# Gate and value projections woven into the attention heads of a two-block transformer kernel

**Profile.** One profiled execution on the slowest core, in us unless ns is written; L12 is line 12 of the kernel. 1 busy time (PEld: TensorE's weight loads), 2 busy tenths in 40 slices (PEclk: granted clock), 3 DMA queues, 4 the chain that ended last, 5 costly groups with the idle time before them and its releaser, 6 DMA issues.

```text
span 2193.0 us, 24742 instructions
## 1 busy us (share of the span) xinstructions
PE 2015.1 (92%) x9742; PEld 1672.9 (76%) x9742; DVE 1555.6 (71%) x1938; ACT 997.4 (45%) x1164; POOL 198.8 (9%) x264
## 2 busy tenths in 40 slices
PE   6999889999998999989979998688999899988996
PEld 5989669787877877768868886567888688777885
DVE  4577674678666787759767777877877787766444
ACT  4444454454444676533343434564333443344442
POOL 1000000000000000001011110260111121000000
PEclk9999889999999999989989999799999899989998
DMA  7566435546654998867648874105987598535550
GB/s 281 191 209 227 135 109 189 186 144 226 214 162 161 332 346 310 282 209 264 198 162 280 278 245 146 42 20 189 317 291 248 197 319 291 192 100 170 192 184 27
DMA packets 252051, 453.03 MB, mean 207 GB/s; under 512 B 11872, under 2 KB 141152, under 8 KB 251936
## 3 DMA queue, kind: packets, MB, share of 16 engines
q1 hardware_dynamic: 224848, 359.17, 48.4%
q0 software_dynamic: 26400, 90.12, 12.4%
q10 hardware_dynamic: 688, 2.16, 0.3%
HBM read 450.35 MB, written 1.05 MB: 206 GB/s over the span
## 4 chain that ended last, share of the span: by engine, by line
PE 80%; DVE 12%; ACT 5%; issue 2%; POOL 1%; DMA 0%; ACTq 0%; DVEq 0%
PE bank L2129 30%; PE bank L2156 14%; PE bank L478 13%; PE bank L537 5%; PE bank L1760 5%; PE bank L1783 3%; DVE lo L269 3%; ACT hi L260 2%; PE bank L2011 1%; PE bank L2140 1%; POOL work L932 1%; PE bank L345 1%; DVE bn L1175 1%; PE bank L1658 1%; DVE work L1269 1%
## 5 line engine op out<-in xcount | busy, mean ns | idle before, releaser
L269 DVE TENSOR_TENSOR lo<-raw,hi 128x2048 fp32r<-128x2048 f32 x330 | 751.8, 2286 | 322.0 <-ACT hi L260 320.1
L260 ACT ACTIVATE hi<-raw 128x2048 fp32r<-128x2048 f32 x330 | 627.9, 1910 | 324.0 <-PE bank L2156 167.5
L2129 PE MATMUL bank<-hi,xt_hi 128*128 128x512 f32 x1008 | 404.3, 401 | 9.6 <-DVE xt_lo L404 9.6
L2129 PE MATMUL bank<-hi,xt_lo 128*128 128x512 f32 x1008 | 396.9, 394 | 0.0
L2129 PE MATMUL bank<-lo,xt_hi 128*128 128x512 f32 x1008 | 396.6, 393 | 0.0
L2129 PEld LDWEIGHTS bank<-hi,xt_hi 128*128 128x128 f32 x1008 | 192.0, 190 | 49.8 <-issue 11.4
L2129 PEld LDWEIGHTS bank<-hi,xt_lo 128*128 128x128 f32 x1008 | 191.7, 190 | 41.7
L2129 PEld LDWEIGHTS bank<-lo,xt_hi 128*128 128x128 f32 x1008 | 192.3, 191 | 38.9 <-issue 0.2
L2156 PE MATMUL bank<-hi,ht_hi 128*128 128x512 f32 x504 | 165.4, 402 | 6.0 <-DVE ht_lo L2215 6.0
L2156 PE MATMUL bank<-hi,ht_lo 128*128 128x512 f32 x504 | 161.3, 394 | 0.0
L2156 PE MATMUL bank<-lo,ht_hi 128*128 128x512 f32 x504 | 160.8, 393 | 0.0
(11 more groups left out here) (388 smaller groups left out, 3293.5 us busy)
## 6 DMA issues: line engine op xcount, KB each, us to landing
raw<-in_ffn_wi SPq DMA_DIRECT2D x220, 512.0 KB, 5.0
raw<-in_w SPq DMA_DIRECT2D x68, 1024.0 KB, 6.5
raw<-in_ffn_wo SPq DMA_DIRECT2D x55, 1024.0 KB, 5.0
raw<-in_w_in SPq DMA_DIRECT2D x40, 1024.0 KB, 5.1
spare<-in_mod_w POOLq DMA_DIRECT2D x76, 512.0 KB, 5.9
b<-in_mod_w POOLq DMA_DIRECT2D x68, 512.0 KB, 5.2
raw<-in_w SPq DMA_DIRECT2D x32, 512.0 KB, 5.0
raw<-in_w_branch SPq DMA_DIRECT2D x12, 1024.0 KB, 5.0
```

What stands on the lines that cost most here:

```text
L260: s.then_inc(s.e.activation(self.m["hi"][:, n % SPLIT_SLOTS, 0:used], self.raw(n)[:, 0:used], ACT.Copy), "act_hi", ("hi", n))
L269: s.then_inc(s.e.tensor_tensor(self.m["lo"][:, n % SPLIT_SLOTS, 0:used], self.raw(n)[:, 0:used], self.m["hi"][:, n % SPLIT_SLOTS, 0:used]. ...
L2129: last = s.e.matmul(ps[:], a[:, kk, tok], b[:, j, :], start=(kk == 0 and p == 0), stop=(kk == KD - 1 and p == 2))
```

**Old kernel.**

| what | value |
|---|---|
| median of three runs | 2193.94 us |
| the profiled execution's own time | 2194.81 us |
| its span in the profile | 2193.0 us |
| PE, DVE, ACT busy | 92%, 71%, 45% of the span |
| mean granted clock of TensorE | 0.952 |
| chain that ended last, by engine | PE 80%, DVE 12%, ACT 5% |

**Task.**

```python
proj = x @ w_in[l]                                   # x is 256 x 1024
da_q, da_k, da_v, r_q, r_k, r_v, r_g, m_q, gate_logits = jnp.split(proj, SPLIT_POINTS, axis=-1)
# differential attention: 8 heads, two softmaxes each, blocks of 128 queries
s = jnp.einsum('bqhcd,bkhcd->bhcqk', q_blk, kf) * scale
s = s - slopes[None, :, None, None, None] * dist[None, None, None]
s = jnp.where(dist[None, None, None] >= 0, s, -jnp.inf)
p = jax.nn.softmax(s, axis=-1)
a = p[:, :, 0] - lam * p[:, :, 1]
o = jnp.einsum('bhqk,bkhe->bqhe', a, vf)
...
o = o * lax.rsqrt(jnp.mean(jnp.square(o), axis=-1, keepdims=True) + EPS) * norm_g
...
gates = jax.nn.sigmoid(gate_logits + b_gate[l]).reshape(B, S, N_BRANCH, D)
branch_d = jnp.einsum('bsnc,ncd->bsnd', jnp.stack([y_da, y_ret, y_mem], axis=2), w_branch[l])
merged = jnp.sum(gates * branch_d, axis=2)
```

**Modification.** It lets a product with `late=True` take three steps for a chunk of 512 columns where it took two, with the evacuation in the third and VectorE's splits one piece less ahead; the gates and the retention's values use it. Gate 2 is stepped between the memory heads, gate 0 and the retention's values between the differential heads, silu follows them around the norm and the turn, and gate 1 is stepped between the retention's heads. Buffers move so that this is possible. Within the differential heads the two maps' scores lie in neighbouring banks and are read by one instruction, and the first softmax's reciprocal is applied when the unit is written out, no longer to the weights.

```diff
 class Rows(Stage):
-    def __init__(self, k, name, lhs, weights, act=None, dve=None, hold=False):
+    def __init__(self, k, name, lhs, weights, act=None, dve=None, hold=False, late=False):
...
             self.n[c].append(self.k.piece(second))
+            if self.late:
+                yield
             self.k.drop(self.use[c])
             yield
...
                 yield
+            if self.late:
+                yield
         s.mark((self.name, "pe"))
...
     def engine(self, s, split, evac):
+        ahead = 1 if self.hold else SPLIT_SLOTS
+        if self.late and split == self.k.split_lo:
+            ahead = SPLIT_SLOTS - 1
         for c in range(len(self.weights)):
-            split(s, self.n[c][0] + (1 if self.hold else SPLIT_SLOTS))
+            split(s, self.n[c][0] + ahead)
             yield
-            split(s, self.n[c][1] + (1 if self.hold else SPLIT_SLOTS))
+            split(s, self.n[c][1] + ahead)
+            if self.late:
+                yield
             for t in range(NT):
...
 class DifferentialHeads(Heads):
+    def score_banks(self, u):
+        return [self.k.take_bank(2 * (u % 2) + c) for c in range(2)]
+
+    def plan(self, s):
+        self.k.use_ring(range(4, 8))
+        yield from super().plan(s)
+        self.k.use_ring([0, 1, 2, 3, 4, 5, 6, 7])
...
-        for c in range(2):
-            s.wait_ge(self.at("scored", u))
-            s.then_inc(s.e.scalar_tensor_tensor(
-                out=sm[:, c, :], in0=self.m["dist"][:, SEQ - nk:SEQ], scalar=-(2.0 ** -(h + 1.0)) / scale,
-                in1=self.k.ps(self.scores[u][c][0])[:, 0:nk], op0=ALU.mult, op1=ALU.add), "dve_out",
-                ("bank", *self.scores[u][c]))
+        first = self.scores[u][0][0]
+        s.wait_ge(self.at("scored", u))
+        s.then_inc(s.e.scalar_tensor_tensor(
+            out=sm, in0=self.m["dist"][:, SEQ - nk:SEQ].unsqueeze(1).to_broadcast([P, 2, nk]),
+            scalar=-(2.0 ** -(h + 1.0)) / scale, in1=self.m["banks"][:, first:first + 2, 0:nk], op0=ALU.mult,
+            op1=ALU.add), "dve_out", *[("bank", *use) for use in self.scores[u]])
...
-        s.then_inc(s.e.reciprocal(st[:, 6:8], st[:, 4:6]), "dve_out")
+        s.then_inc(s.e.reciprocal(st[:, 6:8], st[:, 4:6]), "dve_out", self.at("scale", u))
         s.wait_prev()
         s.wait_ge("lambda")
-        s.then_inc(s.e.tensor_tensor(st[:, 8:9], st[:, 7:8], self.m["lam"][:, 5:6], ALU.mult), "dve_out")
-        s.wait_prev()
-        s.then_inc(s.e.tensor_scalar(sm[:, 0, :], sm[:, 0, :], st[:, 6:7], None, ALU.mult), "dve_out")
+        s.then_inc(s.e.tensor_scalar(st[:, 8:9], st[:, 7:8], self.m["lam"][:, 5:6], st[:, 4:5], ALU.mult, ALU.mult),
+                   "dve_out")
...
-        s.then_inc(s.e.activation(self.y[:, t, h * DA_DV:(h + 1) * DA_DV], out, ACT.Copy), "act_out")
+        s.wait_ge(self.at("scale", u))
+        s.then_inc(s.e.activation(self.y[:, t, h * DA_DV:(h + 1) * DA_DV], out, ACT.Copy, scale=st[:, 6:7]), "act_out")
         s.wait_ge(("own", "squared"))
-        s.then_inc(s.e.activation(self.m["junk"][:], out, ACT.Square, accum_out=self.m["unit"][:, i:i + 1]),
+        s.then_inc(s.e.activation(self.m["junk"][:], out, ACT.Square, scale=st[:, 6:7],
+                                  accum_out=self.m["unit"][:, i:i + 1]),
...
-        pace = Pace(chain(self.mod0a), self.mod0a.steps(), 28)
+        pace = Pace(chain(self.mod0a), self.mod0a.steps(), 24)
...
+        def woven(stage, filler, behind):
+            for i, _ in enumerate(steps(stage)):
+                if i in behind:
+                    next(filler, None)
         beside(self.k_mem, self.q_mem)
-        go(self.mem)
-        beside(self.gate2)
+        filler = steps(self.gate2)
+        woven(self.mem, filler, (2, 5, 7, 9))
         go(self.yt2)
+        for _ in filler:
+            pass
         beside(self.br2)
...
-        filler = steps(self.gate0)
-        for i, _ in enumerate(steps(self.da)):
-            if i in (5, 10):
-                next(filler, None)
+        filler = chain(self.gate0, self.v_ret)
+        woven(self.da, filler, [5 * c + i for c in range(4) for i in (1, 3, 4)])
         go(self.da_norm)
+        filler = chain(filler, self.silu)
+        for _ in range(2):
+            next(filler, None)
+        go(self.yt0)
         for _ in filler:
             pass
-        go(self.yt0, self.br0)
-
-        go(self.qk, self.v_ret)
-        filler = chain(self.silu, self.gate1)
-        for what in steps(self.ret):
-            if what == "scored":
-                next(filler, None)
-        next(filler, None)
+        go(self.br0)
+
+        go(self.qk)
+        filler = steps(self.gate1)
+        woven(self.ret, filler, (0, 2, 4))
         go(self.ret_norm)
         for _ in filler:
             pass
```

More of the change, by code:

```diff
@@ L442 @@
 class Rows(Stage):
-    def __init__(self, k, name, lhs, weights, act=None, dve=None, hold=False):
+    def __init__(self, k, name, lhs, weights, act=None, dve=None, hold=False, late=False):
         super().__init__(k, name)
-        self.lhs, self.weights, self.evac, self.hold = lhs, weights, (act, dve), hold
+        self.lhs, self.weights, self.evac, self.hold, self.late = lhs, weights, (act, dve), hold, late
     def pool(self, s):
-        return iter((None,) * (2 * len(self.weights)))
+        return iter((None,) * ((2 + self.late) * len(self.weights)))
     def plan(self, s):
@@ L560 @@
 class Heads(Stage):
-    score_banks, halved = 1, False
+    halved = False
     def __init__(self, k, name, units, free):
@@ L571, in at @@
         return (self.name, what, u)
+    def score_banks(self, u):
+        return [self.k.bank()]
     def plan(self, s):
@@ L576, in plan @@
             if i + 3 < self.n:
-                self.scores[i + 3] = [self.k.bank() for _ in range(self.score_banks)]
+                self.scores[i + 3] = self.score_banks(i + 3)
             if 0 <= i + 2 < self.n:
@@ L700 @@
 class DifferentialHeads(Heads):
-    score_banks = 2
     def __init__(self, k, name, q, keys, v, y, ready, free):
@@ L771, in write_act @@
         h, t = self.units[u]
-        out, i = self.k.ps(self.mixes[u][0])[:, 0:DA_DV], t * DA_HEADS + h
-        s.then_inc(s.e.activation(self.y[:, t, h * DA_DV:(h + 1) * DA_DV], out, ACT.Copy), "act_out")
+        st, out, i = self.m["st"][:, u % 4, :], self.k.ps(self.mixes[u][0])[:, 0:DA_DV], t * DA_HEADS + h
+        s.wait_ge(self.at("scale", u))
+        s.then_inc(s.e.activation(self.y[:, t, h * DA_DV:(h + 1) * DA_DV], out, ACT.Copy, scale=st[:, 6:7]), "act_out")
         s.wait_ge(("own", "squared"))
-        s.then_inc(s.e.activation(self.m["junk"][:], out, ACT.Square, accum_out=self.m["unit"][:, i:i + 1]),
+        s.then_inc(s.e.activation(self.m["junk"][:], out, ACT.Square, scale=st[:, 6:7],
+                                  accum_out=self.m["unit"][:, i:i + 1]),
                    "act_out", self.at("written", u), ("bank", *self.mixes[u]), ("own", "squared"))
@@ L940, in __init__ @@
     def __init__(self, k, name, lhs, n, dst, free, row, row_free):
-        super().__init__(k, name, lhs, columns(k.d["w_in"][0], 7 * D + n * D, D), dve=self.add)
+        super().__init__(k, name, lhs, columns(k.d["w_in"][0], 7 * D + n * D, D), dve=self.add, late=True)
         self.which, self.dst, self.free, self.row, self.row_free = n, k.tok(dst), free, k.m[row], row_free
@@ L2673, in __init__ @@
         made_a = [("mod0a", "dve"), ("mod0a", "act")]
-        self.gate2 = Gates(k, "gate2", self.x_t, 2, "b2", [("mem", "pe")], "row_b", [])
+        self.gate2 = Gates(k, "gate2", self.x_t, 2, "mg", [], "row_b", [])
         self.yt2 = Lhs(k, "yt2", tok("b4"), [("mem", "act")] * 2, "yt", [("mem", "pe")])
-        self.br2 = Branch(k, "br2", self.yt2, 2, "b2", "gate2", True, [])
+        self.br2 = Branch(k, "br2", self.yt2, 2, "mg", "gate2", True, [])
         self.lam = Lambda(k, "lam", [("gate2", "dve"), ("turn_rows", "turned", 1)], [("mem", "pe")])
@@ L2679, in __init__ @@
         self.k_da = Features(k, "k_da", self.x_t, columns(w_in, D, D), to_feat("k_da", feat("b1"), [("br2", "pe")]))
-        self.v_da = Rows(k, "v_da", self.x_t, columns(w_in, 2 * D, D), act=to_tok("v_da", tok("b2"), [("br2", "dve")]))
+        self.v_da = Rows(k, "v_da", self.x_t, columns(w_in, 2 * D, D), act=to_tok("v_da", tok("b2"), [("mem", "pe")]))
         self.da = DifferentialHeads(k, "da", feat("b0"), feat("b1"), tok("b2"), tok("b3"),
@@ L2688, in __init__ @@
         self.qk = Features(k, "qk", self.x_t, columns(w_in, 3 * D, D), to_feat("qk", feat("b0"), [("br0", "pe")]))
-        self.v_ret = Rows(k, "v_ret", self.x_t, columns(w_in, 4 * D, D), act=to_tok("v_ret", tok("b1"), [("br0", "pe")]))
+        self.v_ret = Rows(k, "v_ret", self.x_t, columns(w_in, 4 * D, D), act=to_tok("v_ret", spare.rearrange("p (t n) -> p t n", t=NT), made_a), late=True)
         self.silu = Rows(k, "silu", self.x_t, columns(w_in, 5 * D, D),
@@ L2692, in __init__ @@
```

(6 more changed lines are left out.)

**Forecast.** The prediction took the differential heads to be bound by the softmax loop between VectorE, ScalarE and TensorE. Filling it saves 22 us, smaller terms gain about 2.3 and 3 and return about 5: about 22 less, 2172 us, range 2163 to 2184.

**After the run.** The kernel now needs 1.1% less time.

The kernel after takes 2170.68 us (median of four runs, 2170.30 to 2171.49) against 2194.43 us before (four runs, 2193.38 to 2197.21): 23.75 us less, ratio 0.989 with a 95% interval of 0.9873 to 0.9907. The predicted time was 2172 us.

A forecast was written before the change was run, and what follows sets the result against it.

The forecast's parts named there:

- The heads' time: Differential heads with all eight pieces between the units: TensorE's 60 us become the floor, 68 us expected, 22 us less.
- The shorter softmax: Differential heads: VectorE loses a scaling of about 0.36 us and one of two start-ups per unit, about 50 us in all.
- VectorE's 4.16 of 5 us busy: Differential heads before, 280 to 285 us: given as showing the softmax loop, not TensorE's work, to be the bound.
- the split's 2.28 us: Woven differential heads: eight splits of 2.28 us each, counted in VectorE's work of about 50 us.
- its strongest case against itself: Differential heads: pieces queue before ready transposes and add to the loop, uncovered retention norm remains; 2199 us; slower 0.03.
- The turn before branch 0: Between 302.26 and 305.67 us: silu's second half covers the 3.4 us there, of which some 2.3 are idle.
- The memory heads and their turn: Memory heads and the transposing of their result: a gain of about 3 us.
- the return in the retention: Retention: two heads lose their cover and the 11 us norm keeps only two pieces before it; about 5 us back.
- The sum: Whole kernel: the heads' gain and the smaller terms together make about 22 us less, 2172 us.

**Why the prediction was right, and where it was so by chance.**

The main cause of the gain: the eight pieces of gate 0 and of the retention's values now run between the units of the differential heads, and the values' own 21.8 us disappear. Heads, gate 0 and values take 67.3 us instead of 89.4. What makes this work are the two delays. With VectorE's splits of these pieces put back to four ahead, the heads take 83.1 us and the kernel 2192.3; with the evacuation put back into the step of the lower piece, 76.0 us and 2186.8; with both, 85.1 us and 2193.3. Without the delays the weaving is thus worth about 4 us in this stretch, less than the 7.6 us that the retention loses in the kernel after.

- **The heads' time.** Predicted were 68 us with TensorE's work of 60 as the floor, that is 22 us less. Measured are 67.3 us with TensorE busy for 64.05 of them. The mechanism and the size are right; the two parts were 60 + 8 and came out as 64 busy + 3 idle, so their sum is nearer than either of them. TensorE's clock belongs to it: it was granted 0.73 of full speed in the heads before, with 5 us slices at 0.50, the lower level of 1.2 GHz, and 1.00 after, 2.4 GHz, as TensorE no longer pauses between the units.
- **The shorter softmax.** The prediction let VectorE lose about 0.36 us and a start-up in a unit and so summed its work in the woven heads to about 50 us; measured are 49.4. That came out right, but it was no part of the gain: the shorter softmax alone left the kernel at 2194.25 us against 2194.83, and without it the woven heads took 67.7 us instead of 67.3, VectorE's 53.5 us still lying below TensorE's 63.8. In the unfilled loop a pair of units took 5.38 us with the shorter softmax against 5.29 before, as the loop then closes through ScalarE's exponentials, write and square, and the last two became longer by the scale that moved there. The prediction named the loop of the three engines rightly but gave VectorE's 4.16 of 5 us busy as its sign; work taken from that engine did not shorten the loop.
- **The delays.** The prediction did not say what the order of the two halves' splits does. It took the split's 2.28 us as a load on VectorE, not as a wait; the wait for ScalarE's split of the same piece, 22.6 us in eight times when both delays are undone, is what its strongest case against itself came near to (pieces that add to the loop instead of filling it), though it named TensorE's queue as the place.
- **The smaller terms.** The turn before branch 0 gained 1.95 us where 2.3 were predicted. The memory heads and their turn gained 1.1 and not 3: TensorE had been busy in these heads before for 14.4 of 15 us (95 to 110 us), and only their turn became shorter, 1.97 us instead of 3.41. The retention lost 7.6 us and not 5. TensorE stands almost idle from 405 to 410 us (1.09 of 5 us busy): the norm ends at 406.3 us, two splits of 4.4 us and gate 1's two additions of 1.2 us stand in VectorE's queue before the turned branch's lower halves, and branch 1 begins at 413.48, at half the clock as it did before (0.50 granted in 410 to 415 us and, before, in 430 to 435). Not foreseen was that the last evacuation of the retention's queries and keys, which the values' pieces had covered, now shows for 0.75 us (369.68 to 370.43).
- **The sum.** Up to branch 1, the product behind the retention, this makes 16.6 us, where the same terms were predicted to make 22. This is the step that failed: the memory term was too large by 1.9 us, the return in the retention too small by 2.6, and the evacuation that now shows was left out. The missing part came from elsewhere. Behind branch 1, in unchanged code, the profiled executions differ by 7.5 us; there a gather and the expert products behind it took 13.31 us before, most of it at half the clock, and 8.46 after, at full clock.

That last part is not shown to be the change's work, and these runs speak against it. The kernel before with 16 transposes added at about 450 us ran the same products in 8.45 us and took 2193.92 us in all, no more than without the added work. In the other five profiled kernels they took 10.05 to 11.69 us, woven or not, so that the kernel before lies at the upper end and the kernel after next to the lower one. The woven kernel with the old softmax reaches branch 1 at the very time of the kernel after, 413.48 us, and its span ends 5.8 us later; its runs lie between 2167.93 and 2181.01 us. Over the eight profiled kernels the stretch from branch 1 to the end took 1755.4 to 1763.0 us, with the kernel after the shortest and the kernel before the longest. TensorE was idle for 137.1 us of it in both of these, and busy for 1625.9 against 1618.4 us with the same 7508 products, at a granted clock of 0.95 against 0.96; so the 7.5 us are products that ran longer at the lower clock, and no waiting. What these runs show is that the stretch moves without any change in it; they do not show what its mean would be for the kernel after, whose four runs lie within 1.2 us. The code up to branch 1 is not free of such luck either: the kernel with the added transposes reached it 3.1 us later than the kernel before, with the same code up to there, but that lies ahead of the heads and in none of the terms above. So by its stages some 17 us of the gain are the change's own (by its median the woven kernel with the old softmax gains 19.4), and the rest, up to 7 us, is how the clock happened to fall in the later stages. That 2172 was met within 1.3 us is in this part luck: a sum that was 5 to 6 us too large, and a tail that gave it back.

The Trainium skill says in "TensorE: Matmul & The Clock Gate", section "What's actually happening", that the clock follows how busy TensorE has lately been and that the observation runs freely, without starting anew with a kernel. This would let the same pause cost the clock in one kernel and not in the other, and the gather and its expert products agree with it: 13.31 us in one run, 8.45 and 8.46 in two others. No run here shows the observation itself.

**What to carry to other kernels.**

When work is woven into a loop over in-order engines, look at each step for a producer and a consumer of the same item that stand in the same step on two engines: putting the consumer one step behind was worth 15.8 us of heads' time here (67.3 instead of 83.1), and an evacuation one step behind its product 8.7 (instead of 76.0). An engine that is busy for 83% of a loop need not be its bound; follow the chain once around the loop, and the next longest way round too, before pricing work that is taken off it. And split a measured gain by stages before believing it: a part of it may lie in code that was not touched.

**What the runs showed of the hardware that was not expected.**

A copy of 128x128 from an accumulator bank took ScalarE 263 ns and, with a scale read for each partition, 355 to 361 ns; the square went from 271 to 361 to 363 ns. So the scaling that left VectorE (286 or 353 ns in a unit) came back as 180 to 190 ns on ScalarE, which is in the loop.

The granted clock fell after short pauses too. In the kernel before TensorE was idle for 1.5 us in front of a gather's second half at 742.15 us, and ran at half the clock (0.50 granted) from about 743 to 752 us; after the same pause of 1.5 us, in front of the same instructions at 724.85 us, the kernel after kept the full clock (1.00).
